# Down projection's end: second halves copied out by ScalarE, roots in pairs, VectorE's scaling behind the attention slots

### What does this kernel compute?

```python
def rmsnorm(x, gain):
    y = x * lax.rsqrt(jnp.mean(x * x, axis=-1, keepdims=True) + RMS_EPS)
    return y * gain
...
    x = x + rmsnorm(m, g_post_mix)            # m: merged mixer output (2048 x 1024 per core)
    h2 = rmsnorm(x, g_pre_mlp)
    a = jnp.square(jax.nn.relu(jnp.einsum('bsd,df->bsf', h2, w_up)))     # D_FF = 4096
    ff = jnp.einsum('bsf,fd->bsd', a, w_down)
    x = x + rmsnorm(ff, g_post_mlp)
```

### What was edited?

In spans 0 to 2 ScalarE copies the second half out of its bank to `HALF` and sums the squares of the copy, and the bank is free with that copy. VectorE computes one root for a pair of tiles, and root and scaling come one unit (tile 0, 2) and two units (tile 1, 3) after the pair's last unit, behind the slot of that unit. GpSimd's adds move likewise. `ENDS` has the units at which this happens. Span 3 stays as it is.

```diff
--- before.py
+++ after.py
@@ -84,7 +84,7 @@
         BANK[_u] = BANK[(_kind, _p, _i, _j - 1)]
     if _last:
         _nd += 1
-        if _kind in ("BP", "BS", "UP", "O") or (_kind == "DN" and _j == 7):
+        if _kind in ("BP", "BS", "UP", "O") or (_kind == "DN" and _j == 7 and _p == NP - 1):
             _nv += 1
             FREED[BANK[_u]] = ("v", _nv)
         else:
@@ -209,6 +209,12 @@
         else:
             _at = AT_U[("UP", _p - 2, 1 + _k * 3 // 2, 0)]
         POOL_AT.setdefault(_at, []).append((_p, _k // 3, _k % 3))
+
+
+ENDS = {}
+for _p in range(NP - 1):
+    for _a in range(4):
+        ENDS[AT_U[("DN", _p, _a | 1, 7)] + 1 + _a % 2] = (_p, _a)
 
 
 def build_nc():
@@ -603,6 +609,12 @@
                     e.activation(FFS[a], bank(u), AF.Copy).then_inc(da, 1)
                     e.wait_ge(da, ACTS[u])
                     square(("da", 4 * p + a), FFS[a], st(MSA, 4 * p + a), JK[:, 0:512])
+                elif kind == "DN" and j == 7 and p < NP - 1:
+                    if a >= 2:
+                        e.wait_ge(fin, 8 * p + 2 * a - 3)
+                    e.activation(HALF[a % 2], bank(u), AF.Copy).then_inc(da, 1)
+                    e.wait_ge(da, ACTS[u])
+                    square(("db", 4 * p + a), HALF[a % 2], st(MSB, 4 * p + a), JK[:, 0:512])
                 elif kind == "DN" and j == 7:
                     square(("db", 4 * p + a), bank(u), st(MSB, 4 * p + a), JK[:, 0:512])
                     if p == NP - 1:
@@ -672,6 +684,18 @@
             def rstd_x1(p, t):
                 e.wait_ge(sq, nsq[("x1", 4 * p + t + 1)])
                 rstd(RX, 4 * p + t, 2, MSX)
+
+            def scale_down(p, a):
+                i = 4 * p + a
+                if p == 0 and a == 0:
+                    e.wait_ge(s_gain[3], 16)
+                if a % 2 == 0:
+                    e.wait_ge(sq, nsq[("db", i + 1)])
+                    rstd(RD, i, 2, MSA, MSB)
+                e.scalar_tensor_tensor(out=HALF[a % 2], in0=HALF[a % 2], scalar=st(RD, i), in1=G4[:, 512:1024], op0=ALU.mult,
+                                       op1=ALU.mult).then_inc(dfb, 1)
+                e.scalar_tensor_tensor(out=FFS[a], in0=FFS[a], scalar=st(RD, i), in1=G4[:, 0:512], op0=ALU.mult,
+                                       op1=ALU.mult).then_inc(dfa, 1)
 
             def pooling(p, g, part):
                 u, sa, sb_ = upool(p, g), upool(p, 4), upool(p, 5)
@@ -777,14 +801,9 @@
                     e.wait_ge(dmm, DONE[u])
                     e.wait_ge(rel, RELS[u])
                     e.tensor_tensor(out=AT[:, a, :], in0=bank(u), in1=HALF[a % 2], op=ALU.mult).then_inc(dv, 1)
-                elif kind == "DN" and j == 7:
+                elif kind == "DN" and j == 7 and p == NP - 1:
                     i = 4 * p + a
-                    e.wait_ge(s_gain[3], 16)
-                    if p < NP - 1:
-                        e.wait_ge(sq, nsq[("db", i)])
-                        rstd(RD, i, 1, MSA, MSB)
-                    else:
-                        e.wait_ge(rsd, a + 1)
+                    e.wait_ge(rsd, a + 1)
                     if a >= 2:
                         e.wait_ge(fin, 2 * i - 2)
                     e.scalar_tensor_tensor(out=HALF[a % 2], in0=bank(u), scalar=st(RD, i), in1=G4[:, 512:1024], op0=ALU.mult,
@@ -793,6 +812,8 @@
                                            op1=ALU.mult).then_inc(dfa, 1)
                 for m in range(SLOTS[n - 1] if n else 0, SLOTS[n]):
                     attend(m)
+                if ENDS.get(n):
+                    scale_down(*ENDS[n])
 
         def pool(e):
             def cast(m):
@@ -801,6 +822,11 @@
                     released(e, m - 4)
                     stored(e, m - 4)
                 e.dma_start(out=slot(m)[:, 0:3072] if kind == "g" else slot(m), in_=w_d[kind][i]).then_inc(s_w[m % 4], 16)
+
+            def add_down(p, a):
+                e.tensor_tensor(out=x1(a)[:, 512:1024], in0=HALF[a % 2], in1=x1(a)[:, 512:1024], op=ALU.add).then_inc(fin, 1)
+                e.wait_ge(dfa, 4 * p + a + 1)
+                e.tensor_tensor(out=x1(a)[:, 0:512], in0=FFS[a], in1=x1(a)[:, 0:512], op=ALU.add).then_inc(fin, 1)
 
             def first_column(n):
 
@@ -834,13 +860,15 @@
                 if kind == "BS":
                     e.wait_ge(dv, VECS[u])
                     e.tensor_tensor(out=MT[:, a, :], in0=PRD[a % 2][0], in1=PRD[a % 2][1], op=ALU.add).then_inc(mt_d, 1)
-                elif kind == "DN" and j == 7:
+                elif kind == "DN" and j == 7 and p == NP - 1:
                     e.wait_ge(dv, VECS[u])
-                    e.tensor_tensor(out=x1(a)[:, 512:1024], in0=HALF[a % 2], in1=x1(a)[:, 512:1024], op=ALU.add).then_inc(fin, 1)
-                    e.wait_ge(dfa, 4 * p + a + 1)
-                    e.tensor_tensor(out=x1(a)[:, 0:512], in0=FFS[a], in1=x1(a)[:, 0:512], op=ALU.add).then_inc(fin, 1)
+                    add_down(p, a)
                 for k in range(SLOTS[n - 1] if n else 0, SLOTS[n]):
                     attend(k)
+                if ENDS.get(n):
+                    q, b = ENDS[n]
+                    e.wait_ge(dfb, 4 * q + b + 1)
+                    add_down(q, b)
                 if u in CHUNK_OF and CHUNKS[CHUNK_OF[u]][1] == u:
                     m = CHUNK_OF[u] + 4
                     if m < len(CHUNKS) and is_cast(m):
```

### What does the profiler show before the change?

One profiled execution on the slowest core, in us unless ns is written; L12 is line 12 of the kernel. 1 busy time (PEld: TensorE's weight loads), 2 busy tenths in 40 slices (PEclk: granted clock), 3 DMA queues, 4 the chain that ended last, 5 costly groups with the idle time before them and its releaser, 6 DMA issues.

```text
span 1182.9 us, 20397 instructions; the slowest of 8 cores (1168.8 to 1182.9 us)
## 1 busy us (share of the span) xinstructions
PE 1022.1 (86%) x6352; PEld 479.1 (40%) x6352; DVE 684.8 (58%) x897; ACT 587.3 (50%) x1064; POOL 404.0 (34%) x431
## 2 busy tenths in 40 slices
PE   3787887988898888799989986996999988969996
PEld 1243333443344443344444443443444433434442
DVE  2276586849864465478796556554776563353301
ACT  3464654654554445456656553446665642263211
POOL 0034353233244465333334545550334462200003
PEclk9898998999899998899999998997999998979998
DMA  8904796787574738933665454462221414924441
GB/s 195 248 18 81 155 193 127 248 161 160 126 144 95 172 87 228 268 113 111 193 149 172 107 144 142 151 241 73 108 107 72 144 54 126 301 90 143 143 142 71
DMA packets 29864, 171.65 MB, mean 145 GB/s; under 512 B 4288, under 2 KB 4288, under 8 KB 16192
## 3 DMA queue, kind: packets, MB, share of 16 engines
q1 hardware_dynamic: 23184, 129.32, 32.1%
q0 software_dynamic: 6576, 41.03, 21.5%
HBM read 173.62 MB, written 37.75 MB: 179 GB/s over the span
## 4 chain that ended last, share of the span: by engine, by line
PE 57%; DVE 16%; DMA 11%; issue 8%; ACT 5%; POOL 1%; DVEq 1%; POOLq 0%; ACTq 0%; SPq 0%
PE pd L479 16%; PE pd L484 15%; PE pd L461 7%; DVE RR L720 6%; PE pt L432 4%; PE pd L450 3%; DMA WS<-w_down 3%; PE pd L469 3%; PE pz L406 3%; DMA WS<-w_gb 2%; PE po L419 2%; PE pd L474 2%; DMA WS<-w_in 2%; DMA WS<-wbf 2%; PE pd L453 2%
## 5 line engine op out<-in xcount | busy, mean ns | idle before, releaser
L720 DVE TENSOR_TENSOR_SCAN RR<-pz,RR,MSK 128x512 f32<-128x512 f32 x192 | 235.6, 1269 | 103.8 <-ACT pz L536 102.5
L824 POOL TENSOR_TENSOR AA<-RR 128x1024 bf16<-128x1024 f32 (+3 forms) x160 | 265.9, 1662 | 8.7 <-DVE RR L720 2.6
L479 PE MATMUL pd<-H,WS 128*128 128x512 bf16 x1024 | 238.4, 389 | 11.0 <-DVE ATB L779 5.7
L484 PE MATMUL pd<-WS,ATB 128*128 128x512 bf16 x1024 | 240.6, 390 | 7.8 <-DMA WS<-w_down 7.8
L536 ACT ACTIVATE pz<-pz 128x512 f32<-128x512 f32 (+3 forms) x320 | 151.6, 515 | 130.9 <-PE pz L406 130.9
L479 PEld LDWEIGHTS pd<-H,WS 128*128 128x128 bf16 x1024 | 99.8, 100 | 130.1 <-issue 26.2
L543 ACT ACTIVATE AS<-pt 128x1024 bf16<-128x1024 bf16 (+3 forms) x160 | 144.0, 900 | 16.5 <-PE pt L432 15.8
L484 PEld LDWEIGHTS pd<-WS,ATB 128*128 128x128 bf16 x1024 | 99.8, 100 | 121.4 <-issue 19.1
L779 DVE TENSOR_TENSOR ATB<-pd,HB 128x512 bf16<-128x512 f32 x128 | 87.0, 686 | 100.2 <-ACT HB L601 95.1
L601 ACT ACTIVATE HB<-pd 128x512 f32<-128x512 f32 x128 | 76.5, 598 | 132.9 <-PE pd L479 110.9
L461 PE MATMUL pd<-HT,WS 128*128 128x512 bf16 x512 | 126.2, 401 | 17.4 <-DMA WS<-w_gb 12.6
(11 more groups left out here) (92 smaller groups left out, 943.0 us busy)
## 6 DMA issues: line engine op xcount, KB each, us to landing
WS<-wbf SPq DMA_DIRECT2D x54, 1024.0 KB, 5.9
wbf<-WS SPq DMA_DIRECT2D x22, 1024.0 KB, 10.7
WS<-wbf SPq DMA_DIRECT2D x20, 768.0 KB, 6.1
WS<-w_up POOLq DMA_DIRECT2D x12, 1024.0 KB, 10.5
WS<-w_down POOLq DMA_DIRECT2D x12, 1024.0 KB, 11.0
WS<-w_gb POOLq DMA_DIRECT2D x12, 768.0 KB, 10.9
X<-x SPq DMA_DIRECT2D x16, 512.0 KB, 9.1
out<-X SPq DMA_DIRECT2D x16, 512.0 KB, 9.0
```

What stands on the lines that cost most here:

```text
L479: i = e.matmul(bank(u), wblk(u, 8 * (a % 4) + k), H2[:, k, :], start=k == 0, stop=k == 7)
L484: i = e.matmul(bank(u), AT[:, 8 * (j % 4) + f, a * 128:(a + 1) * 128], wblk(u, 4 * f, 512), start=j % 4 == 0 and f == 0, stop=j % 4 == 3 a ...
L720: e.tensor_tensor_scan(out=r[:, hd, c0 + 1:513], data0=PZ[(2 * n + hd) % 3][:, c0:512], data1=MSK[:, 0:512 - c0], initial=1.0 if t["diag"] ...
L824: e.tensor_tensor(out=AA[n % 3][:, :, c0:512], in0=r[:, :, c0:512], in1=r[:, :, c0 + 1:513], op=ALU.subtract).then_inc(su_d, 1)
```

### How long did it take before?

| what | value |
|---|---|
| three runs | 1184.57, 1256.11, 1263.28 us (median 1256.11) |
| profiled execution: its time, its span | 1184.43 us, 1182.9 us |
| cores' spans; granted clock | 1168.8 to 1182.9 us; 0.945 to 0.955 |
| busy: PE, DVE, ACT, POOL | 1022.1, 684.8, 587.3, 404.0 us (86, 58, 50, 34%) |
| L484, matmuls of the down projection, x1024 | 240.6 us busy; idle before: DMA w_down 7.8 us |
| L720, scans 128x512, x192 | 235.6 us busy, 1269 ns each |
| L790, scaling from the bank, x16 | 0.75 us each |
| L792, scaling of `FFS`, x16 | 0.74 us each |
| L497 `JK<-pd`, sum of squares from a bank | 0.60 us and 0.20 us for reading the sum |
| PE's waits for L720 in all, before `pz` | 45.9 us, 27 times, longest 4.7 |
| PE's other waits near the spans' ends | 1.04 us for L720 at 709.92; 2.98 us for L720 at 957.77; 2.81 us for L790 at 989.19 |

### Did it help?

The edit saved 1.1% of the run time.

The changed kernel takes 1172.24 us (median of four runs, 1169.82 to 1172.79). The ratio is 0.9892 with a 95% interval of 0.9867 to 0.9917: about 12.5 us or 1.1% faster, and less than the 21 us forecast.

What follows compares the result with a forecast made beforehand. TensorE was taken to be held at the down projection's ends by VectorE's root and scaling ahead of the scan. Waits of 23.5 plus 6 for slower matmuls less 8 remaining gave about 21 us from 1184.4: 1164 us, range 1150 to 1182.

Steps and rivals of the forecast that it cites:

- the 21 us forecast: Ends of spans 0 to 2: about 21 us gained from 1184.4, as 23.5 + 6 - 8.
- The last span: Span 3, whose code is the same: predicted to give nothing.
- 23.5 us of waits: TensorE's waits at the ends of spans 0 to 2, summed; all on the path, since TensorE waits for nothing else there.
- The 8 us: TensorE's waits left after the change: 1 to 2 us per pair of down units, 8 us over the six.
- GpSimd late: At the ends, ScalarE's copy and square delay sigmoids, GpSimd's late adds hold up transposes: 1208 us; slower had chance 0.04.
- the block of root and scaling: First unit's root and scaling stay one block between two scans, near 3.6 us, in slots of some 4.3 us.
- the 4.45 us: End of a pair in the kernel before, 416.22 to 420.67: VectorE's roots and scalings hold back the scan for 4.45 us.
- The term for slower matmuls after a wait: TensorE's matmuls run slower after a wait: near 1 us for each of six longer waits, 6 us gained.

### Why the gain was 12.5 us and not 21

The prediction was 1164 us, in a range of 1150 to 1182, from 1184.4; the kernel takes 1172.2, in the range and on the side forecast, with about three fifths of the gain.

What held: the kernel lost time at the ends of the down projection because VectorE made root and scaling ahead of a scan that TensorE waited for. This order is the main cause of the gain: with root and scaling put back ahead of the slot, and all else as changed, the kernel took 1179.6 us (0.9956 of before, interval 0.9942 to 0.9969), so the order is worth 7.4 of the 12.5 us. The copy by ScalarE alone took 1183.0 us (0.9991, interval 0.9976 to 1.0006), so the freed banks are not where the gain comes from in sum, though they ended a wait of about 3 us in span 2. What the paired root and the later units give apart from the order is a few us (1183.0 to 1179.6 for the two together, GpSimd's later adds included), and no run separates them. The last span gave nothing, as forecast: from its first down unit to the end it takes 66.5 us in both kernels.

The step that failed is the sum's treatment of 23.5 us of waits (those for VectorE's scans and scaling at the ends of spans 0 to 2) as gained but for 8 us, on the ground that TensorE waits for nothing else in these places. That ground did not hold even in the kernel before: on the same core (core 5) TensorE waited there 1.32 and 2.28 us for the weights of the down projection, in span 0, and 2.42 us for GpSimd's difference, in span 2.

```profile
407.42 2.33 PE L484 MATMUL pd<-WS,ATB 128*128 128x512 bf16 x8 [2.28 <-DMA WS<-w_down]
```

The 8 us were nearly right as the sum of what would remain of the waits for the scan: 3.82, 2.25, 1.04 and 1.87 us, 9.0 in all. That is partly luck, as 1 to 2 us had been expected at each of the six ends. What was left out is what waits on VectorE's results once they come later. TensorE's new waits on the same core are 4.48 us for ScalarE and 1.65 us for VectorE's product in span 0, 1.36 us for that product in span 1 (0.23 before), and 4.96 us for GpSimd's difference in span 2 (2.42 before): 4.48 + 1.65 + 1.13 + 2.54 = 9.8 us. So 21 - 9.8 - 1.0 is about 10 us. The six ends (two stretches of TensorE's order in each of spans 0 to 2, around the last units of a pair of tiles) together became shorter by 9.8 us as a mean of the eight cores (177.8 to 168.0), the cores' spans by 10.8 (1176.9 to 1166.1), and the slowest core's time by 12.5. So the ends hold nine tenths of the mean gain; where the rest came from is not settled. Of the 9.8 us, TensorE's idle time is only 3.9 us, where the sum had 15.5 (23.5 - 8); its busy time, for the same instructions, fell by 5.9.

The largest of the new waits is the one for ScalarE in span 0, whose two ends were to give about 7 us (waits of 3.89 and 3.95 us and 2 us of slower matmuls, less a third of the 8 us) and became 1.6 us longer. The last add of that span releases the load of x for span 3, that add came 4 us later, and ScalarE, which works in order, stood 7.55 us for the rows while TensorE's bank hung on the sigmoid behind them. With the loads of two of the four tiles freed from that wait, and nothing else changed, the second of these ends took 29.6 us instead of 36.5, shorter on every core, and the kernel 1166.9 us (0.9857, interval 0.9831 to 0.9884), 5 us less; as this interval overlaps the changed kernel's (0.9867 to 0.9917), it is the stretch that shows it. The forecast followed the change on TensorE and VectorE and never asked who waits for the adds; "GpSimd late" stood in it only as the way to a slower kernel, and of that way the hold of the transposes did come, 2.5 us more of it in span 2, where the timeline has the adds ahead of the difference that the transposes wait for.

The second size that was off is the block of root and scaling: forecast at 3.6 us in slots 4.3 us apart, it took 5.1 us in slots 2.6 us apart (scores issued at 411.88 and 414.49 us) at span 0's first end, where the wait stayed at 3.82 us. Behind the scan, the root meets GpSimd's difference that the same scan releases, and its third operation, a product of two tensors, took 1.83 us instead of 0.16. The hold was there to be seen: of the 4.45 us that the forecast read before the change, for a root of six operations in the trace and not seven, one took 1.47 us, and ended with GpSimd's difference too.

```profile
416.67 1.89 POOL L824 TENSOR_TENSOR AA<-RR 128x1024 bf16<-128x1024 f32 x1
...
417.11 1.47 DVE L632 SCALAR_TENSOR_TENSOR ST<-ST 128x1 f32<-128x1 f32 x1
```

With a root of one-column operations with one tensor each the wait there fell to 2.8 us on every core, and the kernel took 1169.7 us (0.9872, interval 0.9853 to 0.9892, which overlaps the changed kernel's). The Trainium skill states this in "SBUF — State Buffer", section "Who interferes with whom": an operation of VectorE with two inputs in SBUF contends with a GpSimd operation that reads SBUF, and the one that comes second is blocked until the first is done. The changed kernel's trace agrees: VectorE's operation of 1.83 us began 0.07 us after GpSimd's and ended 0.01 us after it (415.95 + 1.83 against 415.88 + 1.89).

The term for slower matmuls after a wait, 6 us, was right in kind and near in size (5.9 us less busy time in the six ends, as a mean of the cores). The size is partly luck: the term counted every longer wait as gone, and waits of 3.8, 4.5 and 5 us stand there still. Busy time and granted clock of TensorE, first the kernel before, without a wait ahead and behind the wait of 3.89 us (a row has the stretch, its length, TensorE's busy time and instructions, the granted clock, and the DMA's share and GB/s):

```profile
416.30:418.20 1.90, 1.90 (x12) 1.00 0.02 4
424.00:425.20 1.20, 1.20 (x5) 0.50 0.00 0
```

and the changed kernel likewise, behind the wait of 3.82 us:

```profile
412.50:414.40 1.90, 1.90 (x12) 1.00 0.00 0
422.50:425.10 2.60, 2.60 (x10) 0.51 0.00 0
```

Without a wait ahead the clock is at the full level (1.00, that of 2.4 GHz), behind either wait at half of it (0.50 and 0.51, 1.2 GHz).

### What carries over to other kernels?

When work is moved behind something, list everything that waits for its result, DMA issues and other engines' in-order waits included, and price the latest of them; a wait that is taken from the bounding engine is gained only as far as none of these comes in its place. Here two of four loads did not need the semaphore that guarded all four, and freeing these two gave back 5 us. And an operation that is placed right behind the one that releases another engine runs beside that engine's work: look at which of the two holds the other.

### What did the runs show of the hardware?

At its new place the scaling is held. Read from PSUM ahead of the slot, the scaling of the second half took 0.749 to 0.752 us in all 16 cases on core 5; read from SBUF behind the slot it took 0.728 to 1.80 us in 12, and that of the first half, between 0.740 and 0.744 us before, up to 2.38 us beside GpSimd's work. Summed over both and all pairs that is 7.2 us per core above the median, where it was 0.0. The new input alone does not do it: with the copy alone, at the old place, the scaling from SBUF took 0.75 us in all 12 cases on core 5. Whether the scaling from PSUM would be held at the new place, no run shows.

The root's third operation, a product of two tensors of two columns, was held in five of the six pairs on core 5, for 0.97 to 1.85 us (the sixth stands where no attention is left), and once in another root. Two-tensor operations on one column were held in the kernel before too, for up to 1.84 us. One-column operations with one tensor input were not held at all: with the root made of them, none of its 72 took more than 0.28 us on core 5.
